# Layer 1's key and value weights fetched in the middle of layer 0's projections, and kept in four places of the ring

## What was changed

Four units of kv take their turn behind the 24th unit of qkv, into places 4 to 7 of raw. GpSimd issues them between the second and third load of the bias. These places are held until the kv projection of layer 1 has read them. From there on the remaining 24 units of qkv, all of o0 and all of pq0 go through places 0 to 3, and layer 0's gathers through 12 places (wide_h, raw 0 to 3, wide_w): six slots. Behind the experts all 16 places are used again, places 4 to 7 last. The fetches behind layer 0's experts are now bq, o1 and pq1, 48 units. The bytes are the same, and so is the arithmetic.

```diff
+HELD, AHEAD = 4, 24
@@
 for _name in QUEUED:
     for _i in range(GROUPS[_name] * PIECES // 2):
+        if (_name, _i) == ("qkv", AHEAD):
+            for _x in range(HELD):
+                _ring("kv", _x)
         _ring(_name, _i)
 _ring_experts(0)
@@
-    for _i in range(_n):
-        _ring(_name, _i)
+    if _name != "kv":
+        for _i in range(_n):
+            _ring(_name, _i)
@@
-FIRST_WIDE = RING_AT["u0", 0]
+FIRST_WIDE, BEHIND_EXPERTS = RING_AT["u0", 0], RING_AT["bq", 0]
 LATE = RING + SPLITS + 1
-WIDE_ORDER = [*range(LATE, WIDE), *((FIRST_WIDE + n) % RING for n in range(RING)), *range(RING, LATE)]
+KEPT = RING - HELD
+WIDE_ORDER = [*range(LATE, WIDE), *range(KEPT), *range(RING, LATE)]
+_turn = (BEHIND_EXPERTS - FIRST_WIDE) % len(WIDE_ORDER)
+LAST_ORDER = WIDE_ORDER[_turn:] + WIDE_ORDER[:_turn] + [*range(KEPT, RING)]
+
+
+def place_of(unit):
+
+    if unit < AHEAD:
+        return unit % RING
+    if unit < AHEAD + HELD:
+        return KEPT + unit - AHEAD
+    if unit < FIRST_WIDE:
+        return (unit - AHEAD - HELD) % KEPT
+    if unit < BEHIND_EXPERTS:
+        return WIDE_ORDER[(unit - FIRST_WIDE) % len(WIDE_ORDER)]
+    return LAST_ORDER[(unit - BEHIND_EXPERTS) % WIDE]
@@
-    _place = _unit % RING
-    if _unit >= FIRST_WIDE:
-        _place = WIDE_ORDER[(_unit - FIRST_WIDE) % WIDE]
+    _place = place_of(_unit)
@@
             for q in range(KVH):
+                if q == 2:
+                    fetch_pool(g, "kv", HELD)
                 bias_load(q)
@@
             for name, n in FETCHED:
-                fetch_pool(g, name, n)
+                if name != "kv":
+                    fetch_pool(g, name, n)
```

## The program it belongs to

```python
# layer 0 (256 tokens)
h = h + diff_attention(rms_norm(h, a_norm), w_qkv, ..., w_o, rel_table)   # w_qkv 2048x6144, w_o 2048x2048
h = h + peer(rms_norm(h, ffn_norm[0]), w_query[0], sub_keys[0], u[0], v[0])
k_sh, v_sh = shared_kv(h, kv_norm_g, kv_w, k_g)                           # kv_w 2048x512, 4 MB
# layer 1
h = h + sliding_window_attention(rms_norm(h, b_norm), k_sh, v_sh, b_w_q, ..., b_w_o)
h = h + peer(rms_norm(h, ffn_norm[1]), w_query[1], sub_keys[1], u[1], v[1])

def peer(xt, w_query, sub_keys, u, v):       # per token: 8 heads, the best 16 experts of each
    q = (xt @ w_query).reshape(tokens, 8, 2, 128)
    sc = einsum('thpd,pnd->thpn', q, sub_keys)
    ...                                       # two top-16 searches give experts (tokens, 8, 16)
    ue, ve = u[experts], v[experts]           # rows of 2048, gathered from 16384
    a = gelu(einsum('thkd,td->thk', ue, xt))
    return einsum('thk,thkd->td', g * a, ve)
```

## Where the time went without the edit

| | before |
|---|---|
| median of 3 runs | 1476.26 us (1474.82 to 1510.61) |
| the profiled execution's own time | 1476.69 us |
| its span (core 2, the slowest) | 1474.7 us |
| cores, fastest to slowest | 1457.3 to 1474.7 us |
| PE busy | 1160.5 us (79%) |
| DVE busy | 850.0 us (58%) |
| moved by DMA | 551.89 MB, mean 374 GB/s |
| DMA in the chain that ended last | 48% |
| PE in the chain that ended last | 36% |

### One profiled run, no edit

One profiled execution on the slowest core, in us unless ns is written; L12 is line 12 of the kernel. 1 busy time (PEld: TensorE's weight loads), 2 busy tenths in 40 slices (PEclk: granted clock), 3 DMA queues, 4 the chain that ended last, 5 costly groups with the idle time before them and its releaser, 6 DMA issues.

```text
span 1474.7 us, 12226 instructions; the slowest of 8 cores (1457.3 to 1474.7 us)
## 1 busy us (share of the span) xinstructions
PE 1160.5 (79%) x3972; PEld 572.8 (39%) x3972; DVE 850.0 (58%) x1546; ACT 428.6 (29%) x904; POOL 319.3 (22%) x306
## 2 busy tenths in 40 slices
PE   4999999999989777777877777777999475565555
PEld 3777777756543222323332322233544211111111
DVE  3767676546886666665645454545223875454544
ACT  4756667455421221211211111112241121111111
POOL 2200010000133211211321211234341252222230
PEclk8999999999999999999999999999999777778786
DMA  9995775479899999999999999999999999999997
GB/s 279 288 293 184 219 244 180 176 250 310 329 426 430 427 428 426 429 428 429 426 429 428 428 427 429 428 428 420 421 420 421 418 392 426 428 428 430 426 428 313
DMA packets 51119, 551.89 MB, mean 374 GB/s; under 512 B 6304, under 2 KB 6544, under 8 KB 8816
## 3 DMA queue, kind: packets, MB, share of 16 engines
q0 software_dynamic: 38352, 464.54, 75.3%
q1 hardware_dynamic: 12704, 86.58, 17.7%
HBM read 549.78 MB, written 1.31 MB: 374 GB/s over the span
## 4 chain that ended last, share of the span: by engine, by line
DMA 48%; PE 36%; DVE 7%; issue 5%; ACT 2%; POOL 1%; another core or an unknown queue 0%; SPq 0%; POOLq 0%; DVEq 0%; ACTq 0%
DMA raw<-in_uv,idx 23%; DMA wide_h<-in_uv,idx 13%; PE ps L1382 8%; DMA wide_w<-in_uv,idx 7%; PE ps L524 6%; PE ps L526 5%; PE ps L525 5%; PE ps L512 4%; PE ps L1045 2%; DMA wide_w<-in_uv,lone 2%; DMA wide_h<-in_uv,lone 2%; PE ps L1034 2%; DMA raw<-in_qkv 1%; DVE raw L1337 1%; DVE wlo L462 1%
## 5 line engine op out<-in xcount | busy, mean ns | idle before, releaser
L1382 PE MATMUL ps<-raw,diag 128*128 128x512 f32 (+1 forms) x768 | 330.7, 694 | 138.1 <-ACT diag L1360 137.7
L1337 DVE CUSTOM_DVE_ANT_0 raw<-raw,xg 128x2048 f32<-128x2048 f32 x96 | 220.1, 2293 | 166.0 <-DMA raw<-in_uv,idx 165.9
L1382 PEld LDWEIGHTS ps<-raw,diag 128*128 128x128 f32 (+1 forms) x768 | 115.9, 189 | 353.5 <-ACT diag L1360 220.7
L1364 ACT ACTIVATE ga<-ua,rstd 128x1 f32<-128x1 f32 x192 | 57.1, 297 | 670.1 <-DVE ua L1337 670.1
L1382 PE MATMUL ps<-wide_h,diag 128*128 128x512 f32 (+1 forms) x384 | 165.9, 690 | 69.5 <-ACT diag L1360 64.1
L462 DVE TENSOR_TENSOR wlo<-raw,whi 128x1024 fp32r<-128x1024 f32 x128 | 155.9, 1223 | 96.0 <-ACT whi L455 95.1
L1382 PE MATMUL ps<-wide_w,diag 128*128 128x512 f32 (+1 forms) x384 | 160.3, 671 | 58.1 <-ACT diag L1360 57.5
L1305 POOL DMA_INDIRECT raw<-in_uv,idx x96 | 111.7, 1164 | 369.9 <-PE ps L1382 168.8
L524 PE MATMUL ps<-whi,hT 128*128 128x512 f32 x352 | 149.3, 424 | 18.4 <-DVE wlo L462 16.2
L455 ACT ACTIVATE whi<-raw 128x1024 fp32r<-128x1024 f32 x128 | 134.1, 1059 | 98.6 <-PE ps L526 89.0
L1337 DVE CUSTOM_DVE_ANT_0 wide_w<-wide_w,xg 128x2048 f32<-128x2048 f32 x48 | 110.0, 2292 | 78.7 <-DMA wide_w<-in_uv,idx 78.7
(11 more groups left out here) (259 smaller groups left out, 1054.1 us busy)
## 6 DMA issues: line engine op xcount, KB each, us to landing
raw<-in_qkv SPq DMA_DIRECT2D x48, 1024.0 KB, 15.6
raw<-in_o SPq DMA_DIRECT2D x16, 1024.0 KB, 5.0
raw<-in_pq SPq DMA_DIRECT2D x16, 1024.0 KB, 9.3
bias_sb<-bias_rows POOLq DMA_DIRECT2D x32, 128.0 KB, 11.4
raw<-in_uv,idx POOLq DMA_INDIRECT x96, 31.0
h<-in_x_window SPq DMA_DIRECT2D x4, 256.0 KB, 6.2
xf<-in_x_far SPq DMA_DIRECT2D x1, 1024.0 KB, 16.7
g_row<-in_g_ffn POOLq DMA_DIRECT2D x1, 1024.0 KB, 4.9
```

What stands on the lines that cost most here:

```text
L1337: nc.vector.tensor_tensor_reduce(out=rows, in0=rows, in1=xg[:, :], scale=1.0, scalar=0.0, op0=ALU.mult, op1=ALU.add, accum_out=b["ua"][:, ...
L1364: nc.scalar.activation(b["ga"][:, k:k + 1], b["ua"][:, k:k + 1], ACT.Gelu_apprx_tanh, scale=rstd[:, norm:norm + 1]).then_inc(gelu_done, 1)
L1382: last = nc.tensor.matmul(to, peers[layer]["diag"][:, k % DIAGS, 0:width], place(unit)[:, q * NB:(q + 1) * NB], start=(k == 0), stop=(k == ...
```

## On the chip

New time over old: 1.0118, so slower.

The changed kernel is slower: 1491.14 us median against 1476.26 us, ratio 1.0118 (95% interval 1.0100 to 1.0137), which is 17.4 us (14.8 to 20.2). Medians here count every run and ratios leave out disturbed ones, so differences are worked out from the ratios, times 1476.3 us; the two medians lie 14.9 us apart. The profiled spans of the four cores that give output are 1487.5 to 1488.4 us, where they were 1469.5 to 1474.7, on average 15.8 us longer. The lines of the code lie 21 further down: L533, L1066, L1326 and L1403 after are L512, L1045, L1305 and L1382 before.

A forecast was written before the change was run, and what follows sets the result against it. It took layer 0's experts to run at the DMA rate and TensorE and VectorE work to bound the stretch before layer 1's gathers; +5.5, +1 and -2 to -3 were summed to about +3 us, 1479 us, range 1469 to 1489.

The forecast's parts named there:

- No gain from the bytes taken out between the expert stages: Between the expert stages: 4 MB less, 9.8 us if DMA-bound, ends nothing sooner; TensorE and VectorE work sets the path.
- 2 to 3 us come back in layer 1: Layer 1: at most 3 us come back, from the last pq1 units landing sooner; summed as -2 to -3.
- Nothing lost in the steady part of layer 0's experts: Steady part of layer 0's experts: six slots cover a round's 29 us, about 8 of them compute; 0 us lost.
- Layer 0's experts end 5 to 6 us later, as the DMA idles at their start: Start of layer 0's experts: DMA idles some 4 us, then 1 to 2 us more; summed as +5.5 us.
- The projections lose 0 to 4 us, set down as 1: Projections before layer 0's experts: four places instead of eight, so jitter may cost 0 to 4 us; summed as +1.
- a faster kernel at 1472 us because layer 1's projections hang on arriving units: Layer 1's projections: if they wait for units, 9.8 us count in full against 5.5, about 1472 us; no separate chance given.

## Afterwards

### Why the prediction was wrong

The change made the kernel 17.4 us slower (1476.26 to 1491.14 us, ratio 1.0118), where 1479 us, 3 us slower, was forecast, with a range to 1489. The main cause is that the four places held for the key and value weights are prefetch taken from the start of layer 0's expert stage, which runs at the DMA rate to its end: in part weights of the expert query are moved late, in part the DMA idles because six gathers fit and not eight. On core 2 layer 0's gathers had moved 6.92 MB less by 440 us, 16.2 us at 428 GB/s, and the stage ended 15.6 us later; over the four cores with output it was 16.4 and 17.1 us. With the held places and next to none of the key and value bytes the kernel was just as slow (+16.8 us).

- **No gain from the bytes taken out between the expert stages: right.** The forecast said that TensorE's and VectorE's work sets the start of layer 1's gathers and that fetches ending 9.8 us earlier would leave the DMA idle. From the end of layer 0's last gather to layer 1's first it took 125.3 us before and 125.3 to 128.1 us after, and the DMA moved 5 GB/s from 1155 to 1160 us, about that gather's issue at 1158.95. With those bytes left out of the kernel before, and nothing else changed, it gained 1.5 us (interval -3.0 to +0.1).
- **2 to 3 us come back in layer 1: right on two cores of four.** From layer 0's end to the end of the kernel it took 2.4 us less on cores 2 and 4 and 0.2 us less on cores 0 and 6, 1.3 us on average.
- **Nothing lost in the steady part of layer 0's experts: right.** From 500 to 1000 us the DMA moved 428 GB/s with six slots as with eight.
- **Layer 0's experts end 5 to 6 us later, as the DMA idles at their start: this step failed.** It had the third gather wait from 388 to 401.6 us, which it did (403.33), and it took the engines to be idle from about 398 us, as if all weights of the expert query were on chip by then. They were so only because eight places had held them. With four places three of these loads on core 2 were still to be issued behind 385 us. Between 385 and 420 us the DMA moved 4.06 MB of weights where it had moved none, about 9.5 us at 428 GB/s (8.0 us as a mean over the four cores), and there was no idle time near 398 us at all (424 GB/s from 400 to 410). The forecast counted idle time and left out bytes that change sides of the boundary.
- **The projections lose 0 to 4 us, set down as 1: mis-sized, and for another reason.** On core 2 their end moved 7 us: the space of their working buffers was free for a gather at 416.84 us instead of 409.63. It was not jitter. The late weights landed 16.0 us after their issue, beside gathers in the other queue, where earlier ones took 6.7, and TensorE was busy 4.59 us of 10. The last two of the four places, both pairs of working buffers and the first place that TensorE frees behind them all came 6 to 7 us later to the gathers. So the DMA idled from 410 to 420 us (share 0.63, 3.7 us) and was not full up to 440 us (408 and 365 GB/s); with six slots there was no other gather to send. This is the rest of the 16.2 us, 6.7 us.
- **The sum.** Its own terms, +5.5, +1 and -2 to -3, add up to 3.5 to 4.5 us and not to 3; the 1 us is small beside the miss.

The two parts alone: four places in the projections with eight slots for the gathers cost 12.4 us (9.7 to 15.1), with the DMA at a share of 0.98 or more behind 400 us; six slots with eight places in the projections cost 7.4 us (4.4 to 10.3), with no weights moved late and the DMA share at 0.44 from 410 to 420 us. Together 19.8 us, less what comes back in layer 1. The forecast missed the first part. Its 5.5 us for the idle time lie within the interval of the second, but that is in part luck: it put most of the idle time near 398 us, ahead of the third gather, where in the run with six slots alone the engines moved 429 GB/s; they stood still from 410 to 415 us, ahead of the fifth, which waited for TensorE's working buffers, a wait that the forecast does not name.

The strongest case against the forecast, a faster kernel at 1472 us because layer 1's projections hang on arriving units, did not come about: on core 2 before and on cores 0, 2 and 4 after, no wait of TensorE there is for them.

### What to carry to other kernels

A ring's places hold bytes that need not be moved later. Ahead of a stretch that runs at the DMA rate, price a place by what it holds when that stretch begins: each unit of 1 MB not yet there costs its 2.45 us, even if the DMA engines are never seen idle. With four places in the projections alone 3.3 MB were late, and the stage ended 11.3 us later. Count the bytes on both sides of the boundary and only then the gaps.

Fetching something early pays only if its old place in the queue was on the path. A run with the bytes left out altogether bounds the gain, here at 3 us, and needs nothing rearranged.

### What the runs showed of the hardware

The loads of weights and the gathers fill the DMA engines at different rates. In the kernel with four places for qkv and o0 and eight for pq0 the engines were, from 350 to 385 us, at a share of 1.00 with 337 GB/s; during the gathers a share of 1.01 is 428 GB/s. The neighbouring core differed between the two: in that kernel core 3 moved 338 GB/s beside core 2's 337, both at a share of 1.00, and in the kernel before it moved 27 GB/s from 500 to 700 us while core 2 moved 428. By the Trainium skill, HBM Reference, section "Specifications (TRN2)", the two cores of a domain share its bandwidth, a core alone measures about 425 GB/s and each of two about 358. The trace agrees for the core alone; with both loading at a full share, each moved some 6% less than that, 337 and 338 GB/s. But queue and packets differ too: in the changed kernel, from 385 to 420 us, the weights' queue moved 4.06 MB in 560 packets and the gathers' 7.90 MB in 530. No run here changed the neighbour's traffic alone, so that it is the cause was not shown. Whatever the cause, the lower rate leaves less room to fill a place again that was given up in the projections: with the engines full, four units missing at the start of the expert query's weights still cost 5.2 us.
